# Dense steps re-placed in a two-block hybrid layer: the second mixer's gate chain, one gate tile, four steps ahead of the fifth mixer, and the point where late weights may load

**Trace summary.** The page is one execution under the profiler, slowest core; times in us unless marked ns, Lnnn a source line. Parts: engine busy times, 40 slices in busy tenths (PEclk is TensorE's granted clock), DMA queues, the critical chain, the costliest instruction groups (busy, mean ns, idle before and its releaser), DMA issues.

```text
span 2978.2 us, 48522 instructions
## 1 busy us (share of the span) xinstructions
PE 2775.7 (93%) x20438; PEld 1525.1 (51%) x20438; DVE 1472.5 (49%) x2420; ACT 1162.3 (39%) x2091; POOL 1064.4 (36%) x934
## 2 busy tenths in 40 slices
PE   7999998999998979989899999989999999997997
PEld 3564645564445634436555445544444767673443
DVE  8863404315994442131577565863357455454212
ACT  4224313445873353242688322222145222325221
POOL 2313211121121038432688325877222112312661
PEclk9999998999999999999999999999999999998999
DMA  3732110020221164313000211222022112116322
GB/s 136 141 106 96 47 57 22 33 96 15 68 98 41 47 230 148 106 36 111 22 22 27 78 43 53 82 85 82 22 86 88 41 34 88 34 42 244 113 92 85
DMA packets 122459, 230.56 MB, mean 77 GB/s; under 512 B 15937, under 2 KB 37057, under 8 KB 122241
## 3 DMA queue, kind: packets, MB, share of 16 engines
q1 hardware_dynamic: 99200, 189.18, 19.9%
q10 hardware_dynamic: 23040, 38.28, 3.6%
HBM read 162.79 MB, written 63.44 MB: 76 GB/s over the span
## 4 chain that ended last, share of the span: by engine, by line
PE 56%; POOL 5%; DVE 4%; ACT 3%; issue 1%; DMA 0%; SPq 0%; POOLq 0%; DVEq 0%; ACTq 0%
PE bank L601 37%; PE bank L604 1%; PE bank L3038 1%; PE bank L1988 1%; PE bank L3031 1%; PE bank L1970 1%; POOL arena L2450 1%; POOL arena L632 1%; PE bank L2319 1%; PE bank L2569 1%; PE bank L2342 1%; PE bank L2329 1%; PE bank L3021 1%; PE bank L561 1%; PE bank L2559 1%
## 5 line engine op out<-in xcount | busy, mean ns | idle before, releaser
L601 PE MATMUL bank<-arena 128*128 128x512 bf16 (+2 forms) x8016 | 1793.8, 383 | 48.8 <-POOL arena L632 12.5
L601 PEld LDWEIGHTS bank<-arena 128*128 128x128 bf16 (+2 forms) x8016 | 780.8, 99 | 1024.7 <-issue 95.1
L632 POOL TENSOR_TENSOR arena<-arena 128x512 bf16<-128x512 f32 (+2 forms) x364 | 488.8, 1365 | 1172.8 <-ACT arena L623 1172.5
L658 ACT ACTIVATE arena<-bank 128x512 f32<-128x512 f32 x144 | 85.3, 592 | 469.0 <-PE bank L601 455.1
L623 ACT ACTIVATE arena<-arena 128x512 bf16<-128x512 f32 (+2 forms) x364 | 204.8, 613 | 7.3 <-issue 3.7
L604 PE MATMUL bank<-arena 128*128 128x256 bf16 (+1 forms) x1152 | 121.8, 269 | 0.0
L853 DVE SCALAR_TENSOR_TENSOR arena<-arena,bank 128x512 f32<-128x512 f32 x80 | 54.5, 686 | 128.1 <-PE bank L601 104.3
L604 PEld LDWEIGHTS bank<-arena 128*128 128x128 bf16 x1152 | 110.4, 98 | 11.3
L883 POOL TENSOR_TENSOR arena<-arena 128x512 f32<-128x512 f32 x64 | 81.0, 1267 | 60.8 <-DVE arena L851 44.6
L859 DVE TENSOR_TENSOR arena<-bank,arena 128x512 f32<-128x512 f32 x32 | 22.1, 692 | 158.5 <-PE bank L601 138.6
L1480 DVE TENSOR_TENSOR arena<-arena 128x16 f32<-128x16 f32 (+9 forms) x182 | 97.1, 533 | 6.4
(11 more groups left out here) (401 smaller groups left out, 3787.2 us busy)
## 6 DMA issues: line engine op xcount, KB each, us to landing
arena<-in_dense SPq DMA_DIRECT2D x356, 256.0 KB, 3.0
gates_first<-arena ACTq DMA_DIRECT2D x72, 256.0 KB, 2.1
arena<-gates_first SPq DMA_DIRECT2D x36, 512.0 KB, 4.8
gates_second<-arena ACTq DMA_DIRECT2D x72, 256.0 KB, 2.0
arena<-gates_second SPq DMA_DIRECT2D x36, 512.0 KB, 4.5
arena<-in_xT SPq DMA_DIRECT2D x16, 512.0 KB, 4.9
y_first<-arena SPq DMA_DIRECT2D x2, 2048.0 KB, 7.5
arena<-y_first SPq DMA_DIRECT2D x8, 512.0 KB, 5.8
```

The source lines that it names most:

```text
L601: op = e.matmul(out, w[:, a, own, u.m0:u.m0 + u.mw], k.operand(u.src, b, kk, u.n), start=kk + n == 0, stop=kk == u.kt - 1 and n == 2)
L632: e.tensor_tensor(w[:, 1, ks, :], k.staged(t, half), w[:, 0, ks, :], ALU.subtract).then_inc(*k.up("weight_low", i, half))
L658: e.activation(k.gate_out[:, slot, :], ps, ACT.Copy).then_inc(*done)
```

**Timings so far.**

| what | value |
|---|---|
| time, median of 3 runs (range) | 2982.66 us (2978.0 to 2987.04) |
| time of the profiled execution | 2979.45 us |
| its span, instructions | 2978.2 us, 48522 |
| mean granted TensorE clock | 0.975 of full speed |
| TensorE matmul busy | 2775.7 us (93%) |
| VectorE busy | 1472.5 us (49%) |
| ScalarE busy | 1162.3 us (39%) |
| GpSimd busy | 1064.4 us (36%) |
| chain that ended last, TensorE's share | 56% |
| dense matmuls of 512 columns (line 601) | 1793.8 us |

**Task.**

```python
h = rmsnorm(x, norm_g)
proj = h @ w_in                      # all mixer inputs and 3 * 1024 gate columns
y_a = s5_mixer(...) * silu(z_a)
y_b = mlstm_mixer(q_b, k_b, v_b, i_b, f_b, ...) * silu(z_b)
y_c = dsa_mixer(...) * silu(z_c)
branch = einsum('blnw,nwd->blnd', stack([y_a, y_b, y_c], axis=2), w_branch)
merged = sum(sigmoid(gate_pre) * branch, axis=2)
x = x + merged @ w_out               # then the second block likewise, with three other mixers
# inside the mLSTM, per head, over all tokens
lf = log_sigmoid(f_pre + fgate_b)    # sums, a running maximum and exponentials of these
                                     # weight the products of queries and keys
```

**Change tried.** The mLSTM's gate chain on ScalarE and VectorE (absolute value, exponential, logarithm, two scans and the sums between) now runs right behind the unit that feeds it, ahead of the dense steps instead of behind them; the steps between it and the heads are 16 in place of 24. The gate tile that this frees moves: the second group of gate tiles is seven tiles, not eight, the single tile ahead of the third mixer's query products is the next one in the list, and the group behind them has 18 tiles, not 17. The SSD mixer gets four dense steps at its head on every engine; then three steps a round for four rounds instead of eight, and 56 steps instead of 48 over the remaining rounds. The unit "open" stands ahead of the second group of the last merge's first branch instead of the fourth; the tiles stay narrow as they were.

```diff
--- before.py
+++ after.py
@@ -373,14 +373,14 @@
         for i in range(2):
             for n in range(HALVES):
                 self.units.append(Unit("mif", (i, n), "C", [t], "h1", KD, MH * i, MH, n))
-        self.gate_tiles(1, "w_in", gates[10:18], (5, 6, 7))
+        self.gate_tiles(1, "w_in", gates[10:17], (5, 6, 7))
         self.token_tiles("tok", "h1", "w_in", G0, 256, 0)
         self.token_tiles("tok", "h1", "w_in", G0 + QR + AD, NTOK - QR, 1)
         self.channel_tile("dk", "h1", "w_in", G0 + QR, 0)
-        self.gate_tiles(1, "w_in", gates[18:19], (4, 5))
+        self.gate_tiles(1, "w_in", gates[17:18], (4, 5))
         self.channel_tile("dqi", "cq", "w_qidx", 0, 0, kt=2, ncol=512)
         self.channel_tile("dq", "cq", "w_uq", 0, 0, kt=2, ncol=512)
-        self.gate_tiles(1, "w_in", gates[19:], (4, 5))
+        self.gate_tiles(1, "w_in", gates[18:], (4, 5))
         for g in range(4):
             self.branch_tiles(1, g, 0, "w_branch0", 4)
         for g in range(4):
@@ -407,7 +407,7 @@
             self.channel_tile("rw", "h2", "w_in_2", R0 + P * i, i)
         self.gate_tiles(2, "w_in_2", gates[14:], (5, 6, 7), narrow=True)
         for g in range(4):
-            if g == 3:
+            if g == 1:
                 self.units.append(Unit("open", 0, "", [], "", 1))
             self.branch_tiles(2, g, 0, "w_out_sb_2", 4, narrow=g < 3)
         for g in range(4):
@@ -1646,7 +1646,7 @@
 def pe_mlstm(k, e):
     s = k.mlstm
     yield MLSTM_IN
-    yield 24
+    yield 16
     view, before = k.ring.take(("m_gates",), ("m_scalar", "gates"))
     e.wait_ge(*k.at(*before))
     for r, (row, event) in enumerate(((s.ig, "a"), (s.F, "mr"))):
@@ -2463,7 +2463,8 @@
 SSD = [(ck, h4) for ck in range(NB) for h4 in range(4)]
 SSD_DEEP = 3
 SSD_ROUNDS = weave(len(SSD), SSD_DEEP, lambda n: 3)
-SSD_STEPS = [3 if i < 8 else 48 * (i - 7) // (len(SSD_ROUNDS) - 8) - 48 * (i - 8) // (len(SSD_ROUNDS) - 8)
+SSD_FIRST = 4
+SSD_STEPS = [3 if i < 4 else 56 * (i - 3) // (len(SSD_ROUNDS) - 4) - 56 * (i - 4) // (len(SSD_ROUNDS) - 4)
              for i in range(len(SSD_ROUNDS))]
 SSD_ORDER = {"tensor": (0, 2, 1), "vector": (1, 0, 2), "pool": (1, 0, 2), "scalar": (1, 2, 0), "sync": (0, 1, 2)}
 SSD_TURN, SSD_GROW = (1, 1, 2), (1, 0, 2)
@@ -2540,6 +2541,7 @@
     e.wait_ge(*k.at("ssd_vector", "rows"))
     e.matmul(view[:, 0:NB * DH], s.lastrow, flat(1), start=True, stop=True).then_inc(*k.up("ssd_tensor", "last"))
     yield SSD_IN
+    yield SSD_FIRST
     for dense, steps in ssd_rounds("tensor"):
         for n, part in steps:
             ck, h4 = SSD[n]
```

**Forecast.** The prediction took TensorE, its matmuls busy 93% of the span, as the bound and summed over its idle time: minus 13, 8, 4 and 8, together minus 33 us, giving 2950 us, 8 times in 10 between 2937 and 2968.

**After the run.** New time over old: 0.9887, so faster.

The kernel after the change takes 2949.68 us (median of four runs, 2943.22 to 2952.51) against 2982.16 us for the kernel before (2978.0 to 2987.04): a ratio of 0.9887, 95% interval 0.9865 to 0.991, 32.5 us less by the medians. The profiled execution took 2949.66 us, its span is 2948.4 us, 29.8 us shorter than before.

The account below looks back on a forecast made before the run.

Parts of the forecast that it names:

- The chain: At the mLSTM's gate-row transposes: TensorE's waits of 10.8 and 2.5 us for VectorE's chain vanish, minus 13 us.
- That sixteen steps cover the chain: In the mLSTM: 16 dense steps of about 1.35 us give 21.5 us, more than the wait for the gate chain.
- The tile behind the sparse attention: Behind the third mixer: the freed gate tile, 10.7 us, fills most of TensorE's 6.11 and 3.02 us waits, minus 8 us.
- SSD: At the SSD mixer's start: four steps cover 5.4 of a 5.8 us wait, GpSimd takes some back, minus 4 us.
- The last merge: In the last merge: earlier loads remove TensorE's 12.5 us wait for split weights, ScalarE standing at loads costs some, minus 8.
- The strongest way to the other side: Merge delayed over 12.5 us, SSD rounds wait for GpSimd, tile only pushes preparation back: about 2995 us; chance of slower 0.03.

**Why the prediction was right, and which of its terms were off.**

The main cause of the measured 32.5 us, about half of it, is the mLSTM's gate chain. Put ahead of its dense steps, and with nothing else changed, it makes the kernel 15.3 us faster (2964.91 against 2980.22 us, ratio 0.9946, interval 0.9929 to 0.9962). The other three edits alone bring 4.1 us (the tile), 7.5 us (SSD; 3.9 by the trace) and 4.5 us (the last merge); the four add up to 31.4 us. The forecast of 2950 us was right in the whole because all four places had TensorE standing still with dense work behind them, as argued. That it met the measured 2949.68 so closely is luck. One term was too small and two were too large: by the traces the four places give 28.8 us, not the 33 of the forecast, and the profiled span fell by 29.8. The measured ratio's interval allows a gain of 27 to 40 us, so the time alone can't tell the two sums apart.

- **The chain: 13 us forecast, 15.8 us measured in the trace of the kernel with the chain alone.** The wait of 10.83 and 2.55 us vanished as said. What the sum left out is the clock: behind the wait it was granted at 0.50, the lower level, after 10.83 us of idle time, and twenty small matmuls took 5.78 us instead of 3.13. That is 2.65 us more; with them the waits give 16.0 us, which the 15.8 measured near the end of the first block agree with.
- **That sixteen steps cover the chain: right, with less room than it seems.** The chain took 13.1 us of ScalarE's and VectorE's time before the change (442.97 to 456.07 us) and 16.4 after it (410.61 to 427.05); the sixteen steps took 20.6 us (409.96 to 430.56). It had become 3.3 us longer: four of VectorE's operations that ran beside GpSimd's weight splits took some 0.8 us more each. The others kept their times, one of them a scan that was already running when GpSimd began its second pair (2.28 us). The same sum of VectorE (line 1804, now 1803), alone before the change:

```profile
447.02 1.21 DVE L1804 TENSOR_TENSOR arena<-arena 4x1024 f32<-4x1024 f32 x1
```

and beside GpSimd after it:

```profile
414.44 3.31 POOL L632 TENSOR_TENSOR arena<-arena 128x512 bf16<-128x512 f32 x2 [22.17 <-ACT arena L623]
...
414.67 2.06 DVE L1803 TENSOR_TENSOR arena<-arena 4x1024 f32<-4x1024 f32 x1
```

  2.06 us in place of 1.21; two splits on GpSimd, 2.27 us when alone, took 3.31 here and 5.01 at the next tile. The Trainium skill, in "SBUF — State Buffer", section "Who interferes with whom", says that a VectorE instruction with two inputs in SBUF contends with a GpSimd instruction that reads SBUF; these rows agree.
- **The tile behind the sparse attention: 8 us forecast, 4.65 measured with the tile and the sixteen steps alone.** The forecast argued that the preparation of the merge's operands "starts when the mixer ends and doesn't wait for the dense work to run out", and from this it took it that the extra tile leaves the preparation as long as it was. That step failed. The preparation does start when the mixer ends, but ScalarE's part and the loads stand in order behind the extra tile's evictions and weight loads: the first wait of the merge ended 24.5 us behind the mixer's last matmul in place of 18.4 (24.0 with the tile and the steps alone). So 9.8 us came in ahead of the mixer and 5.2 of them went back.
- **SSD: 4 us forecast, 3.9 measured** in the trace of SSD alone and in that of the whole change (244.6 us for the rounds and what stands behind them, 248.5 before). The 5.8 us at the start fell to 0.6. That GpSimd would take part of it back was said, and isn't seen as a longer wait (10.1 us against 11.9).
- **The last merge: 8 us forecast, 4.4 measured** (3.9 with this edit alone). The wait of 12.5 us for the split went whole. The forecast had named what would come in its place, ScalarE standing at the loads, but as a delay of the other branches' operands; it was the gate functions that stood behind the landing, 5.5 us, and through them VectorE's evictions and TensorE's banks, 7.2 us. Two kernels show it: with the splits later the two eviction waits vanish, but the sync queue stands at full stages for 24.7 us and the stretch becomes 195.6 us (193.4 before, 189.0 changed); with fewer loads ahead as well it is 185.8 us, a gain of 7.6, close to the forecast.
- **The strongest way to the other side, a kernel of 2995 us, came true in parts only.** It feared that ScalarE's stand and the earlier loads would cost the last merge more than the 12.5 us saved there. ScalarE did stand, for 5.5 us, and the new waits of TensorE came to 7.2 us. It feared that the tile would only push back the preparation behind the sparse attention: it did push it back, by 6.1 us, but 4.65 of the 9.8 us gained ahead of it stayed. And SSD's rounds didn't wait longer for GpSimd.

Still open: in the trace the changed kernel gains another 2.3 us between the SSD mixer and the end of RWKV, and it loses 0.8 us between the first block's end and SSD. No edit acts there; the next section but one shows how much such stretches move by themselves.

**What to carry to other kernels.**

A chain of small operations that only needs an early result belongs right behind that result in every engine's order, with the filler work between it and its user: filler ahead of such a chain hides nothing of it, and an exposed wait can also cost what the lower clock adds behind it (2.65 us here). Where filler is moved into a gap, look at what the filler brings along on the in-order queues (evictions, weight splits, loads), since it may stretch the very preparation that it was to cover. When loads are allowed earlier, the instruction that waits for their landing should not come earlier with them, and no more loads should stand in the queue than there are free buffers. Here the two together brought 3.2 us by the trace (189.0 to 185.8 us for the last merge), which the times don't separate from noise, and the first without the second lost 6.6 us.

**What the runs showed of the hardware that was not expected.**

Stretches that no edit touches move by a few microseconds between kernels. RWKV from its first to its last block matmul (the first of line 2970 to the last of line 3110, or 2976 and 3116) takes 500.6 us before the change, 505.3 with the chain alone, 504.8 with the last merge's edit alone and 498.2 in the whole change. A part of the difference lies in gaps in which TensorE waits for nothing that the profile shows, in the middle of a row of 64x64 matmuls, and in the matmuls behind them. One of them, before:

```profile
2344.13 0.45 PE L3110 MATMUL bank<-arena 64*64 64x64 f32 x9
2346.20 0.39 PE L3110 MATMUL bank<-arena 64*64 64x64 f32 x6 [1.62 <-issue]
...
2346.48 0.63 PE L3117 MATMUL bank<-arena 64*64 64x64 f32 x15
```

and the same after:

```profile
2319.41 0.45 PE L3116 MATMUL bank<-arena 64*64 64x64 f32 x9
2321.73 0.58 PE L3116 MATMUL bank<-arena 64*64 64x64 f32 x6 [1.87 <-issue]
...
2322.21 1.06 PE L3123 MATMUL bank<-arena 64*64 64x64 f32 x15
```

The gap is 0.25 us longer, and this time the fifteen matmuls behind it take 1.06 us instead of 0.63. There are four such gaps in RWKV in each trace (6.3 us in all before, 7.7 with the chain alone, 6.0 after). The clock has its part in this: from 2321.7 to 2325.0 us after the change it is 0.50, in the same place before (2346.2 to 2350.0 us) 1.00. Taken in stretches of 48 us from the first matmul of this line on, it is 0.96 in three stretches with the chain alone, 0.97 in one before and 0.96 in one in the whole change, and 0.99 or 1.00 in all others. By an estimate from these figures 0.96 over 48 us is some 4 us at the lower level, which costs some 2 us; two such stretches more, and 1.4 us of longer gaps, would about make up the 4.7 us between the chain alone and the kernel before. What makes the gaps, and why the clock falls behind some and not behind others, was not tried. For reading results it means that a term of 4 us can be read from a stretch of the trace, start to end, and hardly from the difference of two whole times.
